# Expert results as a high and a low rounded part, placed by one-pass one-hot products; the h store moved to ScalarE's queue and the final norm's weights loaded after the first item

## The chip, the cores and the metric

One core of one Trainium2 chip. The metric is the device time of one execution in microseconds (us). Three runs of the kernel before gave 1240.72, 1241.27 and 1241.25 us, a median of 1241.25 us. Everything is float32 in and out.

## What is computed

A decoder trunk of two layers on 256 tokens of width 1024, and a final RMSNorm. Layer 0 is sliding-window attention and a dense SwiGLU, layer 1 stick-breaking attention and a mixture of eight experts of which each token takes two:

```python
logits = (t @ router).astype(jnp.float32)
top_vals, top_idx = lax.top_k(logits, TOP_K)
gates = jax.nn.softmax(top_vals, axis=-1)
combine = jnp.sum(one_hot(top_idx, N_EXPERTS) * gates[..., None], axis=1)
out = jnp.zeros_like(t)
for e in range(N_EXPERTS):
    out = out + combine[:, e:e + 1] * swiglu(t, w_gate[e], w_up[e], w_down[e])
```

The weights of the experts are 8 x 3 x 1024 x 3584 float32 values, 352 MB, and each is read from HBM once.

## The kernel before, in words

Every engine has its own instruction stream, and semaphores order them. The attention and dense layers run until about 400 us. Their products take each operand as a rounded high part and a low rest (`F32R`), multiplied in one pass each on TensorE. The expert stage fills the rest, some 830 us, as eight *items*, one for each expert, in the order of `items_ordered`. Items 1 and 7 (`LIGHT`) have 2 chunks of 32 token slots, the six others 3 chunks; these are called light and heavy here. Item 7 runs in a loop with a trip count from data, the others are written out.

An item takes 24 loads of 128 x 3584 float32 (1.835 MB): 8 of the gate, 8 of the up, 8 of the down weights. SyncE's queue (SP) issues them in order into ten buffers (`slots`, in `FILL_ORDER`); a load waits until TensorE is through with the load that held its buffer (`load_used`, line 691). The tenth load's buffer, slot 8, lies on `h` and `free_later`, so that `slot_clear` (line 847) makes it wait for `h_stored`, the landing of the normed rows `h` in `h_dram`, and for the first gather. What is queued behind it on SP waits with it.

TensorE works in float32 here, which it runs as two instructions for each product. `gate_or_up` multiplies 32 token slots with 128 x 448 weights on four column groups; `expert_down` does the same with 128 x 256, and in its middle (after `j == 1`) calls `results_back` (line 2396) for the item before: with a one-hot matrix `place_back` (slots to tokens, made by VectorE in `rows_placed`, line 1709) it sends the previous item's results `y_sb` back to token order in four banks, one for each quarter of the features, on four groups of 32 rows. VectorE adds these banks to `x` (`results_added`). For the last item `last_scattered` (line 2453) does it at the end, in two halves of 128 tokens (`scattered`), and after it `row_added` and the final norm follow.

ScalarE's `item` (line 1217) makes the Silu of the gate, and when the item's down product is complete copies it from its banks to `y_sb` (lines 1222 and 1225) and frees the banks. VectorE's `item` (line 1724) multiplies gate, up and weight, transposes, and ends with the transposed input of the next item and `results_added`. `rows_placed` comes first in the next item's VectorE code, and after the last item once more; before the change it needs nothing from the current down product.

GpSimd's queue (POOL) stores `h` in two halves (line 948) and later gathers each item's rows from `h_dram` (line 955). ScalarE's queue loads the weights of the norms (`load_gain`, line 968): those of the final norm at line 1210, before the first item.

Of the kernel before, what the change touches and what calls it, by code (L numbers as in the profile page):

```python
# [6 lines left out]
F32 = mybir.dt.float32  # L7
F32R = mybir.dt.float32r
# [7 lines left out]
P = 128  # L16
# [387 lines left out]
def build(nc, a):  # L404

    ctx = ExitStack()
    with ctx:
        def sb(name, shape, dt=F32):
            return ctx.enter_context(nc.sbuf_tensor(name, shape, dt))
# [10 lines left out]
        kv_area = free_later[:, TB * D:TB * D + 4096]  # L420
        work = free_later[:, TB * D + 4096:TB * D + 4096 + 4608]

        qT = sb("qT", [P, FT, SEQ])
        consts = sb("consts", [P, C_COLS])
        ones = sb("ones", [P, P])
# [134 lines left out]
        w0 = AREA_SLOTS * SLOT  # L560
        gathered = late_area[:, w0:w0 + DT * CAP].rearrange("p (t s) -> p t s", t=DT)
        w0 += DT * CAP
        place_back = late_area[:, w0:w0 + CHUNKS * SEQ].rearrange("p (c s) -> p c s", c=CHUNKS)
        w0 = split_size + input_size
        hidden_turned = late_area[:, w0:w0 + CHUNKS * SPAN].rearrange("p (c f) -> p c f", c=CHUNKS)
        y_sb = qT[:, 0:CHUNKS, 0:OUT]
        h_rows = qT[:, FT // 2:FT // 2 + CHUNKS, :]
        quad_logits = kv_area[:, D:D + SEQ]
        slot_rows = consts[:, C_SLOT:C_SLOT + CHUNKS]
# [10 lines left out]
        load_full = [sem(f"load_full{n}") for n in range(SLOTS)]  # L580
        loads_used = sem("loads_used")
        scattered = sem("scattered")
        hidden_ready = sem("hidden_ready")
        next_rows_ready = sem("next_rows_ready")
        gathered_ready = sem("gathered_ready")
# [319 lines left out]
        def _(pool):  # L905
# [37 lines left out]
                        full(pool, ("z", n - 2, half))  # L943
                nc.gpsimd.tensor_copy(fail_high[n % 2], soft[n % 2]).then_inc(fail_high_ready, 1)  # L944

            for tb in range(TB):
                pool.wait_ge(h_ready, (tb + 1) * GROUPS)
                pool.dma_start(whole_rows(h_dram, tb * P, (tb + 1) * P), h[:, tb, :]).then_inc(h_stored, 16)
            pool.wait_ge(h_stored, 16 * TB)

            def rows_for_next(i):
# [15 lines left out]
        def _(act):  # L967
# [239 lines left out]

            norm(3, added("wo1"), lambda: (routed_part(1), routed_part(3)))
            nc.scalar.preload_act_table(ACT.Exp)
            load_gain(4)  # L1210

            act.wait_ge(gap_ready, 1)
            nc.scalar.activation(picks[:, 5, :], picks[:, 4, :], ACT.Exp).then_inc(gap_exp, 1)
# [3 lines left out]
            def item(i):  # L1217
                for b in range(2 * chunks(i)):
                    p = full(act, ("g", b), i)
                    freed(nc.scalar.activation(by_rows_of_down(swiglu_part(b)), from_bank(p), ACT.Silu), ("g", b))  # L1220
                p = full(act, ("y", 0), i)
                freed(nc.scalar.copy(y_sb[:, 0:2, :], p.rearrange("p (c n) -> p c n", c=2)), ("y", 0))  # L1222
                if chunks(i) == CHUNKS:
                    p = full(act, ("y", 1), i)
                    freed(nc.scalar.copy(y_sb[:, 2, :], p[:, 0:OUT]), ("y", 1))

            b = full(act, ("first gather", 0))
            freed(nc.scalar.copy(gathered[:, 0:4, :], b[:, 0:4 * CAP].rearrange("p (t s) -> p t s", t=4)), ("first gather", 0))
            for n in range(E - 1):
                item(n)  # L1230
            act.wait_ge(items_ready, 1)
            items = act.value_load(n_items[0:1, 0:1], min_val=E, max_val=PASSES * E)
            with act.Fori(E - 1, items) as i:
# [15 lines left out]
        def _(dve):  # L1249
# [459 lines left out]
            def rows_placed(parts):  # L1709
# [4 lines left out]
                    ins = V.tensor_scalar(place_back[:, c, :], iota, slot_token[:, c:c + 1], None, ALU.is_equal)  # L1714
                ins.then_inc(place_back_ready, 1)

            def results_added(i):

                for q in range(GROUPS):
                    p = full(dve, ("back", q), i).rearrange("p (t n) -> p t n", t=TB)  # L1720
                    part = x[:, :, q * OUT:(q + 1) * OUT]
                    freed(V.tensor_tensor(part, part, p, ALU.add), ("back", q))  # L1722

            def item(i, first=False):
# [28 lines left out]
                                h_rows[:, c, :].rearrange("p (t f) -> p t f", t=DT)).then_inc(gathered_ready, 1)  # L1753
                if not first:
                    results_added(i)

            def row_added(tb, dh):
                first = tb * GROUPS + 2 * dh
# [95 lines left out]
        def _(pe):  # L1854
# [541 lines left out]
            def results_back(i):  # L2396

                pe.wait_ge(place_back_ready, i)
                taken(pe, ("y", 0), i - 1)
                if not isinstance(i, int) or chunks(i - 1) == CHUNKS:  # L2400
                    taken(pe, ("y", 1), i - 1 if isinstance(i, int) else E - 2)
                parts = chunks(i - 1) if isinstance(i, int) else CHUNKS
                outs = [begin(pe, ("back", q), i) for q in range(GROUPS)]
                for tb in range(TB):
                    for c in range(parts):
                        for q in range(GROUPS):
                            ins = mm(outs[q][:, tb * OUT:(tb + 1) * OUT], place_back[quad(q), c, tokens(tb)],
                                     y_sb[quad(q), c, :], (tb, c) == (0, 0), c == parts - 1, skip_group_check=True)
                            if (tb, c) == (TB - 1, parts - 1):
                                filled(ins, ("back", q))  # L2410

            def expert_down(i, begun, k):
                for j in range(GROUPS):
# [39 lines left out]
            def last_scattered(i):  # L2453
                pe.wait_ge(place_back_ready, i + 1)
                for b in range(2 * CHUNKS):
                    taken(pe, ("u", b), i if b < 2 * LIGHT_CHUNKS else E - 2)
                for q in range(GROUPS):
                    taken(pe, ("back", q), i)
                taken(pe, ("y", 0), i)
                taken(pe, "next", i)  # L2460
                for tb in range(TB):
                    for c in range(LIGHT_CHUNKS):
                        for q in range(GROUPS):
                            ins = mm(bank[:, tb * GROUPS + q, 0:OUT], place_back[quad(q), c, tokens(tb)],
                                     y_sb[quad(q), c, :], c == 0, c == LIGHT_CHUNKS - 1, skip_group_check=True)
                    ins.then_inc(scattered, 1)

            keep_clock(("first gather", 1), 1)
# [33 lines left out]
```

## Time and profile before

| | us |
|---|---|
| median of three runs | 1241.25 |
| the profiled execution | 1240.56 |
| its span, first to last instruction | 1238.4 |
| expert stage, first item's matmul to the last | 401.1 to 1230.1 |

The profile is of one execution. Its page gives busy time by engine and by slice, and its views give the chain of work that ended last, the instructions in order of time, the waits, and the DMA share by stretch. PE is TensorE's matmuls, PEld its weight loads, DVE VectorE, ACT ScalarE, POOL GpSimd, SP SyncE; a `q` behind a name is its queue of DMA issues. `x` with a number is the count of instructions in a row. The 2.2 us between the span and the execution's own time lie outside the instructions.

### The profile page before, as it was taken

What the parts mean: (1) busy time and instruction counts of PE and PEld (TensorE: products, weight loads), DVE (VectorE), ACT (ScalarE), POOL (GpSimd) and SP (SyncE); (2) the same over time, 40 slices, a digit from 0 to 9 for tenths busy, and PEclk for the clock granted to TensorE, in tenths of its full rate; (3) what the DMA queues carried; (4) which work ended last, traced back from release to release, by engine and by line L of the source; (5) the groups of instructions that cost most, each with busy time, mean ns of one, the idle gap of its engine ahead of it and who ended that gap; (6) DMA issues with size and microseconds to landing.
All of it is one profiled execution on the core that took longest, in us unless ns stands there. A gap on an engine that the chain in (4) does not pass through costs nothing.

```text
span 1238.4 us, 29207 instructions
## 1 busy us (share of the span) xinstructions
PE 1213.7 (98%) x13484; PEld 724.5 (59%) x13484; DVE 408.0 (33%) x742; ACT 240.4 (19%) x353; POOL 42.5 (3%) x54
## 2 busy tenths in 40 slices
PE   9999999999998999998999999999999999999997
PEld 7888888888876446545444533643463354346344
DVE  6977776667775103012002101300210021021022
ACT  6674434363553010000010010001000100100001
POOL 3000000000110000000000000000000000000000
PEclk9999999999999999999999999999999999999999
DMA  9745654566339999999999999999999999999995
GB/s 321 242 137 191 201 188 136 183 225 205 111 117 350 375 422 424 425 422 424 427 422 424 426 425 423 424 425 422 426 424 419 419 407 405 413 402 410 421 422 214
DMA packets 76634, 424.01 MB, mean 342 GB/s; under 512 B 4806, under 2 KB 38704, under 8 KB 51936
## 3 DMA queue, kind: packets, MB, share of 16 engines
q1 hardware_dynamic: 74448, 416.66, 84.0%
q0 software_dynamic: 1648, 4.40, 0.9%
q8 instruction: 106, 1.74, 0.6%
q10 hardware_dynamic: 416, 1.09, 0.2%
q14 instruction: 16, 0.13, 0.0%
HBM read 420.01 MB, written 2.11 MB: 341 GB/s over the span
## 4 chain that ended last, share of the span: by engine, by line
PE 85%; DMA 7%; DVE 4%; issue 2%; ACT 1%; POOL 1%; SPq 0%; POOLq 0%; DVEq 0%
PE bank L1856 84%; DMA raw_area<-in_moe_w_up 3%; DMA late_area<-in_moe_w_down 3%; DVE free_later L1441 1%; ACT free_later L1093 1%; DMA free_later<-bias_dram 1%; DMA bias_dram<-free_later 0%; DMA x<-in_x 0%; DVE split_area L731 0%; PE bank L1899 0%; DVE peak L1451 0%; DVE free_later L762 0%; POOL split_area L944 0%; POOL free_later L926 0%; PE bank L2096 0%
## 5 line engine op out<-in xcount | busy, mean ns | idle before, releaser
L1856 PE MATMUL bank<-raw_area,late_area 128*32 128x448 f32 (+1 forms) x4292 | 343.4, 465 | 0.0
L1856 PE MATMUL bank<-late_area 128*32 128x448 f32 (+1 forms) x4180 | 329.5, 463 | 4.5 <-DMA late_area<-in_moe_w_down 3.3
L1856 PE MATMUL bank<-split_area 128*128 128x512 f32 (+1 forms) x1848 | 330.9, 339 | 1.1 <-DVE split_area L1340 0.8
L1856 PEld LDWEIGHTS bank<-split_area 128*128 128x128 f32 x1848 | 283.4, 189 | 42.5 <-issue 4.5
L1856 PEld LDWEIGHTS bank<-raw_area,late_area 128*32 128x32 f32 x4292 | 155.3, 110 | 171.9 <-issue 134.4
L1856 PEld LDWEIGHTS bank<-late_area 128*32 128x32 f32 x4180 | 149.6, 109 | 170.3 <-issue 129.2
L1856 PE MATMUL bank<-free_later,late_area 128*32 128x448 f32 (+1 forms) x2088 | 177.3, 468 | 2.9 <-DMA raw_area<-in_moe_w_up 2.1
L731 DVE TENSOR_TENSOR split_area<-raw_area,split_area 128x2048 fp32r<-128x2048 f32 (+1 forms) x56 | 122.8, 2198 | 47.1 <-ACT split_area L709 47.1
L1856 PEld LDWEIGHTS bank<-free_later,late_area 128*32 128x32 f32 x2088 | 77.6, 110 | 87.4 <-issue 68.0
L1735 DVE COPY next_slots<-bank 96x3 f32<-96x3 f32 x8 | 1.3, 157 | 372.0 <-PE bank L1856 372.0
L709 ACT CAST split_area<-raw_area 128x2048 fp32r<-128x2048 f32 (+1 forms) x59 | 107.7, 1833 | 72.8 <-PE bank L1856 70.0
L1222 ACT COPY qT<-bank 128x512 f32<-128x512 f32 x8 | 4.7, 587 | 547.7 <-PE bank L1856 547.7
L1746 DVE SCALAR_TENSOR_TENSOR free_later<-bank,slot_sum,free_later 128x448 f32<-128x448 f32 x44 | 30.1, 684 | 198.7 <-PE bank L1856 193.9
L1220 ACT ACTIVATE free_later<-bank 128x448 f32<-128x448 f32 x44 | 24.0, 544 | 246.5 <-PE bank L1856 246.5
L1722 DVE TENSOR_TENSOR x<-x,bank 128x512 f32<-128x512 f32 x28 | 17.4, 682 | 117.8 <-PE bank L1856 117.8
L955 POOL DMA_INDIRECT qT<-h_dram,next_row x24 | 23.1, 962 | 763.0 <-DVE next_row L1739 758.1
L1512 DVE TENSOR_REDUCE free_later<-bank 128x256 f32<-128x512 f32 x48 | 31.9, 684 | 1.3
L1748 DVE STREAM_TRANSPOSE late_area<-free_later 128x448 f32<-128x448 f32 x44 | 28.4, 646 | 1.5
L1856 PE MATMUL bank<-qT,late_area 32*128 32x256 f32 x352 | 21.3, 383 | 0.8 <-ACT qT L1222 0.8
L1856 PEld LDWEIGHTS bank<-qT,late_area 32*128 32x128 f32 x352 | 17.3, 185 | 4.9 <-issue 4.1
L1706 DVE COPY next_sum<-next_slots 32x3 f32<-32x3 f32 x108 | 17.2, 159 | 1.8
L996 ACT ACTIVATE free_later<-x 128x512 f32<-128x512 f32 x20 | 12.5, 629 | 18.8 <-DVE x L1265 15.0
(198 smaller groups left out, 432.5 us busy)
## 6 DMA issues: line engine op xcount, KB each, us to landing
raw_area<-in_moe_w_gate SPq DMA_DIRECT2D x27, 1792.0 KB, 15.4
late_area<-in_moe_w_down SPq DMA_DIRECT2D x26, 1792.0 KB, 23.7
raw_area<-in_moe_w_down SPq DMA_DIRECT2D x26, 1792.0 KB, 24.2
late_area<-in_moe_w_gate SPq DMA_DIRECT2D x25, 1792.0 KB, 18.1
late_area<-in_moe_w_up SPq DMA_DIRECT2D x25, 1792.0 KB, 20.1
raw_area<-in_moe_w_up SPq DMA_DIRECT2D x25, 1792.0 KB, 18.8
free_later<-in_moe_w_up SPq DMA_DIRECT2D x14, 1792.0 KB, 17.2
free_later<-in_moe_w_gate SPq DMA_DIRECT2D x12, 1792.0 KB, 24.1
```

The source lines that it names most:

```text
L709: nc.scalar.copy(high[n % SPLIT][:, :, 0:c], raw[r][:, :, 0:c]).then_inc(high_done, 1)
L731: nc.vector.tensor_tensor(low[n % SPLIT][:, :, 0:c], raw[n % RAW][:, :, 0:c], high[n % SPLIT][:, :, 0:c].bitcast(F32), ALU.subtract).then_ ...
L955: pool.indirect_dma_start(out=h_rows[:, c, :], out_offset=None, in_=h_dram[:, :], in_offset=bass.IndirectOffsetOnAxis(next_row[c][:, 0:1], ...
L996: nc.scalar.activation(h[:, tb, cols], x[:, tb, cols], ACT.Square, accum_out=sumsq[:, tb, dh:dh + 1]).then_inc(sumsq_ready, 1)
L1093: ins = nc.scalar.activation(s[:, n, c0:c1], s[:, n, c0:c1], ACT.Exp, bias=shift[:, m, tb, n:n + 1], accum_out=row_sum[:, m, tb, n:n + 1])
L1220: freed(nc.scalar.activation(by_rows_of_down(swiglu_part(b)), from_bank(p), ACT.Silu), ("g", b))
L1512: ins = V.tensor_reduce(out[:, s * SEQ:(s + 1) * SEQ], p.rearrange("p (a s) -> p s a", a=2), axis=AX.X, op=ALU.add)
L1706: ins = V.tensor_copy(next_sum[j * QUAD:(j + 1) * QUAD, c, :], next_slots[c * QUAD:(c + 1) * QUAD, :])
L1722: freed(V.tensor_tensor(part, part, p, ALU.add), ("back", q))
L1746: freed(V.scalar_tensor_tensor(hidden_part, from_bank(p), weight, hidden_part, ALU.mult, ALU.mult), ("u", b))
L1748: V.transpose(hidden_turned[:, b // 2, b % 2 * PART:(b % 2 + 1) * PART], swiglu_part(b)).then_inc(hidden_ready, 1)
L1856: return nc.tensor.matmul(out, lhsT, rhs, start=start, stop=stop, **kw)
```

## The change

It does three things.

1. ScalarE copies each item's results rounded to `F32R` (`y_high`); VectorE then subtracts that copy from the bank (`results_low`, at the end of its `item`) into `y_low`, and VectorE, not ScalarE, frees the banks. `place_back` is written as `F32R`. `results_back` and `last_scattered` multiply the one-hot matrix with the high and then the low part, so that each float32 product becomes two one-pass products. `results` lies on the same bytes as `qT`.
2. The two stores of `h` are issued by ScalarE's queue, each when its half of `h` is ready; GpSimd only waits for them.
3. `load_gain(4)` stands behind item 0 in ScalarE's code.

```diff
-        y_sb = qT[:, 0:CHUNKS, 0:OUT]
+        y_high = results[:, 0:CHUNKS, :]
+        w0 = AREA_SLOTS * SLOT + DT * CAP + CHUNKS * SEQ
+        y_low = [results[:, CHUNKS, :], results[:, FT - 1, :], split_area[:, w0:w0 + OUT]]
...
-            for tb in range(TB):
-                pool.wait_ge(h_ready, (tb + 1) * GROUPS)
-                pool.dma_start(whole_rows(h_dram, tb * P, (tb + 1) * P), h[:, tb, :]).then_inc(h_stored, 16)
             pool.wait_ge(h_stored, 16 * TB)
...
             nc.scalar.preload_act_table(ACT.Exp)
-            load_gain(4)
+            for tb in range(TB):
+                act.wait_ge(h_ready, (tb + 1) * GROUPS)
+                act.dma_start(whole_rows(h_dram, tb * P, (tb + 1) * P), h[:, tb, :]).then_inc(h_stored, 16)
...
-                freed(nc.scalar.copy(y_sb[:, 0:2, :], p.rearrange("p (c n) -> p c n", c=2)), ("y", 0))
+                nc.scalar.copy(y_high[:, 0:2, :], p.rearrange("p (c n) -> p c n", c=2)).then_inc(results_high, 1)
                 if chunks(i) == CHUNKS:
                     p = full(act, ("y", 1), i)
-                    freed(nc.scalar.copy(y_sb[:, 2, :], p[:, 0:OUT]), ("y", 1))
+                    nc.scalar.copy(y_high[:, 2, :], p[:, 0:OUT]).then_inc(results_high, 1)
...
                 item(n)
+                if n == 0:
+                    load_gain(4)
...
+            def results_low(i):
+
+                dve.wait_ge(results_high, ahead_of(i, 2, 1) + 1)
+                p = full(dve, ("y", 0), i)
+                for c in range(2):
+                    ins = V.tensor_tensor(y_low[c], p[:, c * OUT:(c + 1) * OUT], y_high[:, c, :].bitcast(F32), ALU.subtract)
+                freed(ins, ("y", 0))
+                if chunks(i) == CHUNKS:
+                    dve.wait_ge(results_high, ahead_of(i, 2, 1) + 2)
+                    p = full(dve, ("y", 1), i)
+                    freed(V.tensor_tensor(y_low[2], p[:, 0:OUT], y_high[:, 2, :].bitcast(F32), ALU.subtract), ("y", 1))
...
                 if not first:
                     results_added(i)
+                results_low(i)
...
                     for c in range(parts):
-                        for q in range(GROUPS):
-                            ins = mm(outs[q][:, tb * OUT:(tb + 1) * OUT], place_back[quad(q), c, tokens(tb)],
-                                     y_sb[quad(q), c, :], (tb, c) == (0, 0), c == parts - 1, skip_group_check=True)
-                            if (tb, c) == (TB - 1, parts - 1):
-                                filled(ins, ("back", q))
+                        for y in (y_high[:, c, :], y_low[c]):
+                            for q in range(GROUPS):
+                                low = y is y_low[c]
+                                ins = mm(outs[q][:, tb * OUT:(tb + 1) * OUT], place_back[quad(q), c, tokens(tb)], y[quad(q), :],
+                                         (tb, c) == (0, 0) and not low, c == parts - 1 and low, skip_group_check=True)
+                                if (tb, c) == (TB - 1, parts - 1) and low:
+                                    filled(ins, ("back", q))
...
```

`last_scattered` is changed in the same way as `results_back`.

## Rows read from the trace of the kernel before

**Rows 1.** The page: TensorE's and the other engines' busy time; DMA share by slice (tenths).
```profile
PE 1213.7 (98%) x13484; PEld 724.5 (59%) x13484; DVE 408.0 (33%) x742; ACT 240.4 (19%) x353; POOL 42.5 (3%) x54
DMA  9745654566339999999999999999999999999995
```

**Rows 2.** Chain that ended last, expert stage: start, us, engine, what, count.
```profile
552.25 33.95 DMA late_area<-in_moe_w_down
...
617.92 38.08 DMA raw_area<-in_moe_w_up
...
656.14 495.16 PE bank L1856 x6784
...
1227.39 0.59 ACT qT L1222
...
1228.10 1.19 PE bank L1856 x16
```

**Rows 3.** Matmuls in order of time at 656 us; brackets: idle before, releaser.
```profile
656.14 1.72 PE L1856 MATMUL bank<-free_later,late_area 128*32 128x448 f32 x8 [2.07 <-DMA raw_area<-in_moe_w_up]
...
660.08 0.95 PE L1856 MATMUL bank<-raw_area,late_area 128*32 128x448 f32 x8
```

**Rows 4.** Matmuls of `results_back` in items 2 and 3, and what starts behind.
```profile
685.10 2.01 PE L1856 MATMUL bank<-qT,late_area 32*128 32x256 f32 x32
687.04 0.63 PE L1856 MATMUL bank<-late_area 128*32 128x256 f32 x7
...
795.72 2.87 PE L1856 MATMUL bank<-qT,late_area 32*128 32x256 f32 x48
798.52 1.72 PE L1856 MATMUL bank<-free_later,late_area 128*32 128x256 f32 x28
```

**Rows 5.** One-pass products of layer 1's first projection, and what starts behind.
```profile
270.73 3.11 PE L1856 MATMUL bank<-split_area 128*128 128x256 f32 x24 [0.32 <-DVE split_area L1340]
273.68 1.03 PE L1899 MATMUL bank<-ident_tile,x 128*128 128x128 f32 x8
```

**Rows 6.** Weight loads of `results_back`: item 1's first eight; all as one group (mean ns).
```profile
571.11 0.31 PEld L1856 LDWEIGHTS bank<-qT,late_area 32*128 32x128 f32 x8 [0.41 <-issue]
...
L1856 PEld LDWEIGHTS bank<-qT,late_area 32*128 32x128 f32 x352 | 17.3, 185 | 4.9 <-issue 4.1
```

**Rows 7.** SP's queue of issues in order of time: loads 9, 23 and 24 (from 0).
```profile
409.07 0.33 SPq L871 DMA_DIRECT2D free_later<-in_moe_w_up  x1
...
464.62 0.33 SPq L875 DMA_DIRECT2D raw_area<-in_moe_w_down  x1
473.04 0.35 SPq L871 DMA_DIRECT2D raw_area<-in_moe_w_gate  x1
```

**Rows 8.** Windows of 1 us; the last two columns are DMA share and GB/s.
```profile
407.00:408.00 1.00, 1.00 (x16) 0.45 (x12) 0.93 (x8) 0.00 (x0) 0.00 (x0) 1.00 0.25 104
...
410.00:411.00 1.00, 1.00 (x16) 0.45 (x12) 0.00 (x0) 0.00 (x0) 0.00 (x0) 1.00 1.18 229
```

**Rows 9.** The second `h` store's issue, both stores' us to landing; the gain load's.
```profile
396.45 0.54 POOL L948 DMA_DIRECT2D h_dram<-free_later  x1 [3.39 <-DVE free_later L1296]
...
DMA to landing us min/median/max: 12.0/12.3/12.6
...
gain_row<-in_final_norm ACTq DMA_DIRECT2D x1, 512.0 KB, 12.2
```

**Rows 10.** VectorE in order of time: `rows_placed` after item 7; a 128x256 copy from a bank.
```profile
1217.51 0.16 DVE L1711 TENSOR_SCALAR slot_token<-slot_sum 128x3 f32<-128x3 f32 x1
...
1217.90 0.62 DVE L1714 TENSOR_SCALAR late_area<-consts,slot_token 128x256 f32<-128x256 f32 x2
...
390.88 0.42 DVE L1652 COPY free_later<-bank 128x256 f32<-128x256 f32 x1
```

**Rows 11.** Windows late in the stage; columns as in rows 8.
```profile
1100.00:1150.00 50.00, 50.00 (x832) 29.37 (x827) 13.55 (x31) 0.00 (x0) 0.00 (x0) 1.00 0.98 402
...
1220.00:1222.00 2.00, 2.00 (x44) 1.21 (x40) 0.00 (x0) 0.00 (x0) 0.00 (x0) 1.00 0.39 159
```

More of the change, by code:

```diff
@@ L421, in build @@
         work = free_later[:, TB * D + 4096:TB * D + 4096 + 4608]
+        with nc.sbuf_tensor("results", [P, FT, SEQ], F32R) as results:
+            pass
         qT = sb("qT", [P, FT, SEQ])
@@ L562, in build @@
         w0 += DT * CAP
-        place_back = late_area[:, w0:w0 + CHUNKS * SEQ].rearrange("p (c s) -> p c s", c=CHUNKS)
+        place_back = split_area[:, w0:w0 + CHUNKS * SEQ].rearrange("p (c s) -> p c s", c=CHUNKS)
         w0 = split_size + input_size
         hidden_turned = late_area[:, w0:w0 + CHUNKS * SPAN].rearrange("p (c f) -> p c f", c=CHUNKS)
-        y_sb = qT[:, 0:CHUNKS, 0:OUT]
+        y_high = results[:, 0:CHUNKS, :]
+        w0 = AREA_SLOTS * SLOT + DT * CAP + CHUNKS * SEQ
+        y_low = [results[:, CHUNKS, :], results[:, FT - 1, :], split_area[:, w0:w0 + OUT]]
         h_rows = qT[:, FT // 2:FT // 2 + CHUNKS, :]
@@ L582, in build @@
         scattered = sem("scattered")
+        results_high = sem("results_high")
         hidden_ready = sem("hidden_ready")
@@ L2462, in last_scattered @@
                     for c in range(LIGHT_CHUNKS):
-                        for q in range(GROUPS):
-                            ins = mm(bank[:, tb * GROUPS + q, 0:OUT], place_back[quad(q), c, tokens(tb)],
-                                     y_sb[quad(q), c, :], c == 0, c == LIGHT_CHUNKS - 1, skip_group_check=True)
+                        for y in (y_high[:, c, :], y_low[c]):
+                            for q in range(GROUPS):
+                                low = y is y_low[c]
+                                ins = mm(bank[:, tb * GROUPS + q, 0:OUT], place_back[quad(q), c, tokens(tb)], y[quad(q), :],
+                                         c == 0 and not low, c == LIGHT_CHUNKS - 1 and low, skip_group_check=True)
                     ins.then_inc(scattered, 1)
```

## The prediction, made before the change was run

> **What bounds the kernel now.** I read the page first: TensorE's matmuls are busy 98% of the span, and the DMA share is full in nearly every slice from the thirteenth on [rows 1]. Two resources are full at once, so shares don't tell which one sets the end; the chain of waits does. It shows two regimes [rows 2]. Up to 656 us it runs through loads that land 34 and 38 us after their issue: there TensorE catches up with the transfers in light item 1 and waits for them, for the last time 2.07 us at 656 [rows 3]. From 656.14 on the chain is TensorE alone, 495 us and on to the copy at 1227.39: heavy items take it longer than their loads take to arrive. So a microsecond of TensorE's work counts after 656 and not before, and a microsecond of transfers counts before 656 and not after. Then comes a tail in series: ScalarE's copy, the last one-hot products, and the final norm [rows 2].
>
> Rate of the loads: those issued at 552.25 and 617.92 land at 586.20 and 656.00 [rows 2]; by the code they are the last of item 1 and the sixteenth of item 2, 16 loads apart. With one item's gather between (0.39 MB, 0.9 us at the 424 GB/s that a load's 1.835 MB in 4.3 us makes) a load takes (69.8 - 0.9)/16 = 4.30 us.
>
> **Results in two parts: the products.** Before, each (token block, chunk) is two sets of four instructions, one per group of rows, so 12 sets in a heavy call and 8 in a light one. Start to next start, a heavy call takes 2.80 us and a light one 1.94 [rows 4], that is 0.233 and 0.243 a set; 256 columns in two passes at the 2.4 GHz level (granted clock 1.00) are 0.213. After, the count of instructions and weight loads stays, and each makes one pass instead of two. The trace of before has no one-pass product on 32 rows. The nearest is the one-pass product of the same 256 columns on all rows, 24 in 2.95 us, 0.123 us each [rows 5], with a weight load of the same 128 columns before each. The bounds are 0.107 (256 columns at 2.4 GHz) and no concurrency of the four groups, 4 x 0.123 = 0.49 a set. I take 0.127, the full-array row plus a few ns of stagger, because the four groups do load weights side by side: eight loads begin and end within 0.31 us although one lasts 0.185 [rows 6]. Heavy: 12 x 0.127 = 1.53, a saving of 1.27; light: 8 x 0.127 = 1.02, a saving of 0.92. Calls after 656 are that in item 2 (for the light item 1) and those in items 3 to 7: 0.92 + 5 x 1.27 = **7.3 us saved**. The call in item 1 lies in the regime of transfers and saves nothing.
>
> The Trainium skill, on its page "TensorE: Matmul & The Clock Gate", in the section on packing small matmuls, says that a weight load overlaps running matmuls only when it goes to other rows of the array. By that rule a group's own load (128 columns, 107 ns by the same page) would be exposed before each pass, an estimate of 0.21 a set and almost no saving; it is the first rival. Rows 5 speak against it, since on the whole array, where every load goes to the rows in use, load and product together take 0.123.
>
> **What hides the new VectorE work.** A subtraction from a bank of 128 x 256 is like the 0.42 us copy [rows 10]; two or three an item, some 1.2 us. `results_low` makes VectorE wait for the end of the item's down product, so queued behind it are the next item's `rows_placed`, `choose` and weights, which before ran in the middle of the down product. TensorE wants those only after the gate, 384 instructions later in a heavy item and 256 in a light one; at the 832 in 50 us of a late stretch [rows 11] that is at least 15 us of cover. The banks that VectorE now frees are wanted there (bank 7) or later. Zero inside the stage; without that cover it would be up to 2 us an item.
>
> **The tail.** After item 7 the cover is gone. Before: copy ends 1227.98, products start 1228.10 [rows 2], `rows_placed` was done at 1218.5. After: copy, two subtractions (0.84 at most, 2 x 0.42), then `rows_placed` (1217.51 to 1218.52, 1.01 us) [rows 10], about 1.7 us later in all. The first half of `last_scattered`, 1.19 us for 4 sets, could lose 4 x 0.11 = 0.4. But TensorE would have idled 2.5 us by then, and after 2.07 us of idleness at 656 its instructions took 1.72 us for eight instead of the 0.95 of a few microseconds later, as at half the clock [rows 3], so I expect this stage at half clock and no saving. The second half lies behind VectorE's additions. **1.7 us lost**, bounds 1.2 and 2.1.
>
> **The store of h.** Load 9 goes out at 409.07, when the second half of `h` has landed, 396.45 + 12.6 [rows 7, 9]; the DMA share has fallen to 0.25 by 407 and rises again at 410 [rows 8]. So the store costs some 3 us of transfers. On ScalarE's queue the gain load of the same size, issued at about the same time, took 12.2 [rows 9]: the queue changes 0.4. The Trainium skill, page "DMA: Bandwidth & Descriptors", section "Issuing engines are not separate DMA queues", says that issuing from another engine saves issue time alone; by it the last rival below would hold. What helps more is that the gain load no longer competes: 0.52 MB, 1.24 us. I take the restart 1.6 us earlier, with bounds of 0.4 (the queue alone) and 3 (no gap at all).
>
> Not all of that arrives. Loads 9 to 23 are 15 x 4.30 + 0.9 = 65.4 us of transfers from 410.2, to 475.6; load 24 can't be issued before TensorE frees its buffer at 473.04 [rows 7] and starts 1.1 us later. The margin is 1.5 us: the gain is at most that. And the gain load itself now comes behind item 0, in the regime of transfers, and costs its 1.24 us there. **Net 0.3 us gained** at 656 (bounds 0.8 lost, if the restart moves by 0.4, and 0.9 gained, if a load takes 1% longer than 4.30 and the margin so is 0.6 larger). ScalarE issues the stores where it waited for `h` for the gain load before, so nothing new is queued behind that wait but one issue more, ahead of the exponential of the gates; GpSimd loses two issues and keeps its wait.
>
> **Sum.** -7.3 + 1.7 - 0.3 = -5.9 us, on the profiled execution's 1240.56 (span 1238.4 and 2.2 around it) 1234.7; that execution is 0.7 below the median of 1241.25, on which the sum gives 1235.4. I forecast **1235.4 us**, between the ends 1233 (sets at 0.107: 12 x 0.126 x 5 + 1.0 = 8.6 saved, tail 1.2, store 0.9) and 1238 (end set by transfers, below).
>
> **Rivals.**
> - *Transfers set the end again.* The last loads stream until about 1221 [rows 11], and the last one is wanted by the last 64 instructions, 16 sets of 0.23 before the copy at 1227.39, from 1223.7: a margin of 2 with the landing. A faster TensorE frees buffers earlier, but DMA has little idle time to give: 402 of 424 GB/s in 1100 to 1150 [rows 11] is 2.6 us, and earlier stretches have less. If the transfers move forward by only 3, the end moves by 3 + 2 instead of 7.3: 1241.25 - 5.0 + 1.4 = 1237.7. For it: both are full. Against: TensorE waits for nothing in the last 570 us.
> - *Weight loads exposed*, 0.23 a set as now: -0.3 + 1.7 = +1.4, 1242.6. Against it rows 5 and 6.
> - *The four groups don't run side by side in one-pass products.* Then a set is 4 x 0.123 = 0.49 and 68 sets (8 + 60) after 656 take 17.4 us more, the tail 1 more: about 1261, slower. The point from which it decides: with 1.4 us lost elsewhere, the change loses from 0.213 us a set on, and over 0.2% from 0.250. Against it rows 4: the two-pass products of the same shapes run four at once.
> - *The store lands no earlier*: restart 0.4, so 0.8 lost: 1236.5, inside the forecast's range.
>
> **How the numbers follow.** Forecast with its ends 64%, transfers at the end 14%, exposed loads 9%, no concurrency 5%; 8% for a wait not seen here, half of it within 0.2% and half slower. Measurement tells 0.2%, 2.5 us, from no change. Faster is 64 + 14 = 78, same 9 + 4 = 13, slower 5 + 4 = 9 in 100. The range for 8 in 10 reaches from 1232.5 to 1240.5: forecast and transfers, with 2 us for what adds to them.
>
> **What the profile would show.** `results_back` at 1.5 us for 48 instructions in heavy items; load 9 issued near 407.5; the wait at 656 about as long as now; from the copy to the last products 2.4 us instead of 0.7, with `rows_placed` in between. The forecast is wrong if a set takes over 0.2 us, if TensorE waits for loads after 1150, or if VectorE's subtractions hold up a gate or an up product.

## The result, and the profile after

The kernel after takes 1243.12 us (median of 22 runs), the kernel before 1241.04 (22 runs): a ratio of 1.0016, 95% interval 1.0010 to 1.0021. That is 2.1 us slower, just under the 0.2% that counts as a change here; the forecast was 5.9 us faster, with a range that ended at 1240.5. The profiled execution of after has a span of 1241.2 us, against 1238.4.

The products themselves came out nearly as forecast. Matmuls of after in order of time, `results_back` in item 1 (heavy call) and item 2 (light call), the wait at 656, and item 7; brackets give the idle time before and what ended it:

```profile
571.90 0.87 PE L1875 MATMUL bank<-results,split_area 32*128 32x256 f32 x20
...
573.53 0.84 PE L1875 MATMUL bank<-raw_area,late_area 128*32 128x256 f32 x10
...
656.88 0.96 PE L1875 MATMUL bank<-free_later,late_area 128*32 128x448 f32 x8 [2.03 <-DMA raw_area<-in_moe_w_up]
...
684.17 1.22 PE L1875 MATMUL bank<-results,split_area 32*128 32x256 f32 x32
685.32 0.64 PE L1875 MATMUL bank<-late_area 128*32 128x256 f32 x8
...
1189.08 0.96 PE L1875 MATMUL bank<-free_later,late_area 128*32 128x448 f32 x8 [1.27 <-DMA raw_area<-in_moe_w_up]
...
1206.85 3.66 PE L1875 MATMUL bank<-late_area 128*32 128x256 f32 x64 [1.51 <-DMA late_area<-in_moe_w_down]
...
1223.95 3.66 PE L1875 MATMUL bank<-raw_area,late_area 128*32 128x256 f32 x64 [1.47 <-DMA raw_area<-in_moe_w_down]
1231.29 1.23 PE L1875 MATMUL bank<-results,split_area 32*128 32x256 f32 x32 [3.68 <-issue]
```

A heavy call takes 573.53 - 571.90 = 1.63 us and a light one 1.15, against 2.80 and 1.94 [rows 4]. But TensorE, which waited for no load after 656 before, now waits for seven of them in item 7, the last one included; waits for loads after 1150 were one of the prediction's own signs of being wrong. The chain that ended last says it in one piece more than before [rows 2] (start, us, what):

```profile
618.71 38.04 DMA raw_area<-in_moe_w_up
656.88 488.02 PE bank L1875 x6740
1145.39 42.47 PE bank L1875 x453
1188.01 35.90 DMA raw_area<-in_moe_w_down
1223.95 3.71 PE bank L1875 x64
1230.08 1.21 issue
```

TensorE's own stretch from 656 is 488.02 us instead of 495.16: 7.1 us were won by 1145. Only 5.5 of them are the products'. The same piece of the chain of two runs described below, of e3 (no split) and of e7 (with the split):

```profile
656.72 493.48 PE bank L1857 x6784
```

```profile
656.15 489.71 PE bank L1873 x6759
```

After the wait at 656 the granted clock fell in before and in e7, and did not in after and in e3 (the last section has the windows). Like compared with like, the split saves 495.16 - 489.71 = 5.45 and 493.48 - 488.02 = 5.46; the clock is the other 1.7.

Then the chain passes through the last load, issued at 1188.0 and landed at 1223.9. Before, that load was issued at 1194.4 and landed at 1223.5. Issued 6.4 us earlier, it landed 0.4 us later: the transfers had nothing to give. Windows of 2 us of after (the last two columns are DMA share and GB/s) show how the stream ends:

```profile
1210.00:1212.00 2.00, 2.00 (x60) 1.51 (x52) 0.00 (x0) 0.00 (x0) 0.00 (x0) 1.00 1.00 417
1212.00:1214.00 2.00, 2.00 (x44) 1.20 (x40) 1.83 (x4) 0.00 (x0) 0.00 (x0) 1.00 0.86 358
1214.00:1216.00 2.00, 1.44 (x28) 0.67 (x24) 0.65 (x2) 0.00 (x0) 0.00 (x0) 1.00 0.49 208
1216.00:1218.00 2.00, 2.00 (x44) 1.17 (x38) 0.00 (x0) 0.00 (x0) 0.00 (x0) 1.00 0.54 229
1218.00:1220.00 2.00, 1.39 (x28) 0.61 (x24) 0.00 (x0) 0.00 (x0) 0.00 (x0) 1.00 0.49 202
1220.00:1222.00 2.00, 2.00 (x44) 1.23 (x40) 0.00 (x0) 0.00 (x0) 0.00 (x0) 1.00 0.40 165
```

For 8 us the share is one half while TensorE waits for loads: half of the 16 DMA engines are done with everything, the others still work. The trace records 16 completions for each load, one from each DMA engine, which has moved eight rows of 14,336 bytes by then. Their times (us), for load 8, load 136 and the last load, number 191, of the kernel after, and the last load before:

```
after 8    406.1 406.1 406.2 406.2 406.3 406.3 406.4 406.4 | 406.5 406.9 407.0 407.0 407.6 408.1 409.3 409.5
after 136  966.6 966.7 966.9 967.0 967.2 967.3 968.0 969.9 | 978.6 978.6 978.7 978.8 978.8 980.5 980.7 981.1
after 191  1213.6 1213.7 1213.7 1213.8 1214.5 1214.5 1214.7 1214.7 | 1221.5 1221.7 1221.8 1223.0 1223.1 1223.2 1223.5 1223.9
before 191 1219.9 1219.9 1220.0 1220.0 1220.1 1220.4 1220.7 1221.0 | 1221.7 1221.8 1221.9 1222.3 1222.7 1223.0 1223.1 1223.5
```

Eight engines run ahead and eight fall behind: 3 us apart at load 8, 14.5 at load 136. A load is there when its last engine is. From load 8 to the last, the late engines take (1223.9 - 409.5) / 183 = 4.45 us a load in both kernels. They are not slow all the time: from one load to the next it is 4.29 to 4.30 us in the median for each of the 16 completions in order; the lag comes in steps. The early ones come to wait for buffers late in the stage, before more than after (load 144 was issued 1.3 us after its first engine was through with load 143, in after 1.7 us ahead of that), which is why the last load's completions lie closer together there although the last of them came at about the same time.

The tail is longer too. ScalarE, VectorE and TensorE of after in order of time, from the last down product's copy on:

```profile
1227.68 0.59 ACT L1226 CAST results<-bank 128x512 fp32r<-128x512 f32 x1 [57.42 <-PE bank L1875]
...
1228.39 0.76 DVE L1728 TENSOR_TENSOR results<-bank,results 128x256 fp32r<-128x256 f32 x2 [13.74 <-ACT results L1226]
1229.06 0.16 DVE L1717 TENSOR_SCALAR slot_token<-slot_sum 128x3 f32<-128x3 f32 x1
...
1229.45 0.61 DVE L1720 TENSOR_SCALAR split_area<-consts,slot_token 128x256 fp32r<-128x256 f32 x2
...
1231.29 1.03 PEld L1875 LDWEIGHTS bank<-results,split_area 32*128 32x128 f32 x32 [4.15 <-issue]
...
1232.09 1.88 DVE L1779 TENSOR_TENSOR x<-x,bank 128x512 f32<-128x512 f32 x3 [2.02 <-PE bank L1875]
```

From the copy's start to the products' start it is 3.61 us, before 0.71 [rows 2]. VectorE is done at 1230.06; the 1.21 us behind it are "issue" in the chain: in `last_scattered` TensorE's waits for the banks stand behind its wait for `place_back`, and are worked off one by one only then: eleven waits from 1230.11 to 1231.20, about 0.1 us each.

So the loss of the profiled pair is two terms: the last load lands 0.44 later (1223.91 for 1223.47), and from there to the end it is 17.30 us instead of 14.97, 2.33 more. Together 2.8.

### The profile page after: what moved, and what is told of

The parts are those of the page before. It is cut to its first block, busy times and chain, and to the rows that moved or that the text cites. A ratio compares the mean times of both kernels' runs of the same rounds, so it can differ in the third digit from the quotient of the medians.

```text
span 1241.2 us, 29244 instructions
## 1 busy us (share of the span) xinstructions
PE 1206.3 (97%) x13484; PEld 719.2 (58%) x13484; DVE 416.8 (34%) x764; ACT 240.3 (19%) x353; POOL 41.4 (3%) x52
## 4 chain that ended last, share of the span: by engine, by line
PE 82%; DMA 10%; DVE 4%; issue 2%; ACT 1%; POOL 1%; DVEq 0%; POOLq 0%; SPq 0%
PE bank L1875 81%; DMA raw_area<-in_moe_w_up 3%; DMA raw_area<-in_moe_w_down 3%; DMA late_area<-in_moe_w_down 3%; DVE free_later L1447 1%; ACT free_later L1095 1%; DMA free_later<-bias_dram 0%; PE bank L1918 0%; DMA bias_dram<-free_later 0%; DVE split_area L736 0%; DVE peak L1457 0%; DVE free_later L767 0%; POOL split_area L949 0%; POOL free_later L931 0%; PE bank L2115 0%
## 5 line engine op out<-in xcount | busy, mean ns | idle before, releaser
L1875 PE MATMUL bank<-split_area 128*128 128x256 f32 (+2 forms) x1896 | 334.4, 337 | 1.1 <-DVE split_area L1346 0.8
L1875 PEld LDWEIGHTS bank<-split_area 128*128 128x128 f32 (+1 forms) x1896 | 285.8, 189 | 42.5 <-issue 4.5
L1226 ACT CAST results<-bank 128x512 fp32r<-128x512 f32 x8 | 4.7, 586 | 547.9 <-PE bank L1875 547.9
L1728 DVE TENSOR_TENSOR results<-bank,results 128x256 fp32r<-128x256 f32 x16 | 6.1, 420 | 138.0 <-ACT results L1226 138.0
L1875 PE MATMUL bank<-results,split_area 32*128 32x256 f32 x304 | 12.0, 287 | 3.7 <-issue 3.7
```

Source lines behind the costliest of these rows:

```text
L1875: return nc.tensor.matmul(out, lhsT, rhs, start=start, stop=stop, **kw)
```

## The experiments

Theory A: in the kernel before, the stream of loads and TensorE ended together, and the landing of the last load, set by the late DMA engines, sets the end; the change pays for a longer tail and gets nothing for the faster products. Theory B: TensorE's chain sets the end, as forecast, and the change loses its gain through something it does itself. Each kernel's last landing (its sixteenth completion), what follows it and the span, from its profiled execution:

```
                              last load landed   from there to the end   span     median, before beside it
before                             1223.47              14.97             1238.44
after                              1223.91              17.30             1241.21   1243.12, 1241.04
e1_no_back                         1223.55              14.82             1238.37   1240.61, 1241.2
e2_split_only                      1223.70              17.21             1240.91   1244.20, 1241.2
e3_store_and_gain_only             1223.55              14.81             1238.36   1240.63, 1241.2
e4_short_tail_gain_last            1222.54              15.20             1237.75   1239.57, 1241.2
e5_fewer_down_products             1220.67              15.49             1236.16   1238.48, 1241.24
e6_extra_rows_on_eight_engines     1227.31              17.34             1244.65   1247.22, 1241.24
e7_short_tail                      1223.39              15.20             1238.59   1240.49, 1241.24
e8_store_by_scalar_gain_last       1221.83              15.21             1237.04   1239.57, 1241.24
e9_narrow_down_products            1224.28              16.50             1240.78   1241.85, 1240.86
e10_split_down_products            1257.09              21.06             1278.15   1279.96, 1240.86
e11_before_lighter_stream          1219.40              14.93             1234.33   1235.85, 1240.99
e12_after_lighter_stream           1211.55              17.20             1228.74   1231.49, 1240.99
```

**No one-hot products at all, in the kernel before.** `results_back` is cut to 8 products of 8 columns an item, so the expert results of items 0 to 6 are not placed.

```diff
-                for tb in range(TB):
-                    for c in range(parts):
-                        for q in range(GROUPS):
-                            ins = mm(outs[q][:, tb * OUT:(tb + 1) * OUT], place_back[quad(q), c, tokens(tb)],
-                                     y_sb[quad(q), c, :], ...
+                for q in range(GROUPS):
+                    for tb in range(TB):
+                        ins = mm(outs[q][:, tb * OUT:tb * OUT + 8], place_back[quad(q), 0, tokens(tb)],
+                                 y_sb[quad(q), 0, 0:8], ...
```

> The kernel before, with results_back cut to 8 products of 8 columns that keep its signals: the one-hot products that send items 0 to 6 back to token order are left out. TensorE loses about 2.6 us of work in each heavy item and 1.8 in the light one, some 15 us after 656 us. Theory A (the stream of expert loads sets the end, through the slowest of the 16 DMA engines that each load waits for): the last down load still lands at about 1223 us, TensorE waits for it, and the time stays within 1 us of the kernel before. Theory B (TensorE sets the end after 656 us, as the prediction had it, and transfers only from a smaller gap on): the time falls by 7 us or more, to 1234 or less.

Measured: 1240.61, ratio 0.9999 (0.9989 to 1.0008). More than the change saves was taken from TensorE and nothing came off. Its chain, as in after, goes through the last load:

```profile
1140.47 42.47 PE bank L1856 x453
1183.08 40.47 DMA raw_area<-in_moe_w_down
1223.59 3.71 PE bank L1856 x64
```

Item 7 starts at 1140.47, 11 us earlier than before; the last load, issued 11.3 earlier, lands at 1223.55. Theory B falls.

**Parts alone.** The split alone on the kernel before, and the store and the gain alone:

> The changed kernel with the store of h back on GpSimd's queue and the final norm's weights loaded before the first item, as in the kernel before: the split of the results alone. Theory A (stream sets the end): nothing is gained in the stage, and the tail behind the last load grows by what its trace showed, 4.4 us instead of 1.9 from the last down product to the first addition to x; so 2.5 us slower than the kernel before, about 1243.5. Theory B (products gain about 6 us before the last item, as the changed kernel's trace shows, and the moved loads take it back): 1235 to 1238.

Measured: 1244.20, ratio 1.0023 (1.0013 to 1.0032).

> The kernel before with the two stores of h on ScalarE's queue and the final norm's weights loaded after item 0, and no split. Theory A: the stream restarts 0.7 to 1.6 us earlier and carries the 0.5 MB of the norm's weights (1.2 us) inside; the end moves by their difference, between 0.5 us earlier and 0.5 us later: 1240.5 to 1241.5. Theory B (moved loads take back what the split gains): 3 to 6 us slower than the kernel before.

Measured: 1240.63, ratio 1.0000 (0.9990 to 1.0009). The whole loss is the split's, and lies in its tail (17.21 behind the last landing). Store and gain move nothing that shows in the time: against before, the mean of the late eight completions of load 24 comes 1.0 us earlier (481.6 for 482.6), and that of load 40, behind the gain load, 0.6 later (554.4 for 553.8).

**The tail, and the gain's place.** In e7 `rows_placed` of every item, not of the last one alone, moves into the item itself, before its subtractions, and TensorE takes its waits for the banks first. In e4 the gain of the final norm is also loaded after the last item, behind the stream. In e8 the gain's place is that of e4, on the kernel before with the store on ScalarE's queue.

```diff
                 if not first:
-                    rows_placed(range(chunks(i - 1) if isinstance(i, int) else CHUNKS))
...
                     results_added(i)
+                rows_placed(range(chunks(i) if isinstance(i, int) else CHUNKS))
                 results_low(i)
...
-                taken(pe, ("y", 0), i)
                 taken(pe, "next", i)
+                taken(pe, ("y", 0), i)
...
-                if n == 0:
-                    load_gain(4)
...
+            load_gain(4)
             k = len(NORMS) - 1
```

> The changed kernel with two places mended: VectorE makes place_back of an item before it takes up the item's results (rows_placed ahead of results_low, in the item itself), and the final norm's weights are loaded behind the last item instead of behind item 0. Theory A: the tail loses the 1.0 us of rows_placed and the 1.2 us between it and TensorE's start, and the stream loses 1.2 us: 3.4 us below the changed kernel, about 1239.7. Theory B (transfers matter only in the light last item): the tail's 2.2 us alone, about 1240.9.

Measured: 1239.57, ratio 0.9988 (0.9978 to 0.9998).

> The changed kernel with the end alone reordered: the last item's one-hot rows are placed before the low parts are made, and TensorE takes the waits for the other banks ahead of the wait for the low parts. Theory A (the last load's landing sets the start of the tail, and the tail is 2.5 us longer than before): the 1.2 us of waits and one of the two steps of VectorE leave the path, 1241.0 to 1241.5, span about 1239. If the change's loss lay in the products, 1243.

Measured: 1240.49, ratio 0.9995 (0.9986 to 1.0005); 2.6 below after, half a microsecond more than expected. The products now start 1.52 us behind the copy's start, as e7's trace shows:

```profile
1227.16 0.58 ACT L1226 CAST results<-bank 128x512 fp32r<-128x512 f32 x1 [55.89 <-PE bank L1873]
...
1228.68 1.22 PE L1873 MATMUL bank<-results,split_area 32*128 32x256 f32 x32 [1.58 <-DVE results L1728]
```

> The kernel before with h stored by ScalarE's queue and the final norm's weights loaded after the last item, no split. Theory A (the stream of loads, by its slowest DMA engine, sets the end): the 512 KB of the gain leave the stream, 32 KB on each engine, about 1.2 us: 1239.5 to 1240. If the end is TensorE's, the gain's place is worth nothing: 1240.6 as with the gain behind the first item.

Measured: 1239.57, ratio 0.9987 (0.9977 to 0.9997). Taking 512 KB out of the stream brings the last load forward by 1.7 us (1223.55 in e3, 1221.83 here) and the time by 1.1. These two kernels are the fastest that compute everything, by little. With the split or without, bytes taken out of the stream moved the end, but not by the same way. In e4 the chain passes through the last load. In e8 it doesn't: TensorE waits for a load for the last time at 654.73, 1.4 us earlier than before, and is alone from there; the last load lands 0.5 us before it is wanted.

**Lighter stream.** If A is right, the products' saving is real and only hidden. Both kernels, with one byte in 48 of the stream left out (half of the sixth gate load of items 1 to 7, whose products then use old weights):

```diff
+                        if m == 5 and not (isinstance(i, int) and i == 0):
+                            slot, src = slot[:, 0:SLOT // 2], src[:, 0:SLOT // 2]
                         sp.dma_start(slot, src).then_inc(arrived, 16)
```

> The kernel before, with the sixth gate load of every item but the first cut to half of its columns (1 byte in 48 of the stream left out, so part of the results is computed from old weights). The slowest DMA engine's 4.43 us a load becomes 4.34 on the mean, so the stream can run about 15 us ahead by the end and no longer sets it. Theory A (transfers and TensorE ended together in the kernel before): only the waits near 552, 586, 618 and 656 us shrink and the rest is TensorE's chain, 1235 to 1240. If the stream alone had set the end, the whole 15 us would come off: 1226.

Measured: 1235.85, ratio 0.9956 (0.9940 to 0.9973). From 653.66 on its chain is TensorE's work alone.

> The changed kernel with the same cut of the stream. Theory A (the products' saving is real on TensorE and was only hidden by the stream): it comes out below the kernel before with the same cut by the forecast's own terms with the tail as measured, 7.3 + 0.3 - 2.5 = 5 us, and TensorE has no wait for a load in the last item. Rival (the products' saving is not TensorE's path at all): 2 us above it, as in the kernels as they are.

Measured: 1231.49, ratio 0.9927 (0.9911 to 0.9944). With the stream out of the way the change gains 4.4 us (5.6 between the two spans), where 5 were expected. Of e12 the waits of TensorE after 600 us:

```profile
PE bank L1877 <- issue: 4.1, 2, 3.6
PE bank L1877 <- DMA raw_area<-in_moe_w_down: 0.3, 1, 0.3
```

It waits 0.3 us for one load; the 3.6 are the tail's.

**Why half of the engines fall behind.** Theory C: they also carry the fetches of TensorE's instructions. Theory D: they are slower for another reason. One DMA queue of the profile carries only instructions; the page of after, and of e5, which leaves out three of the seven spans of every down product (its results lack them):

```profile
span 1241.2 us, 29244 instructions
...
q8 instruction: 106, 1.74, 0.6%
```

```profile
span 1236.2 us, 25020 instructions
...
q8 instruction: 89, 1.46, 0.5%
```

```diff
                     for s, c in order:
...
                         cols = slice(c % 2 * OUT, (c % 2 + 1) * OUT)
+                        if s in (1, 4, 5):
+                            continue
```

> The changed kernel with three of the seven spans of the down products left out on TensorE (its output lacks them); loads, their order and their waits stay. In the trace of the changed kernel one queue carries only instruction fetches, 85 packets of 16 KB between 410 and 1223 us, 6.5 us apart while the down products run and 11.5 us apart elsewhere, and the 16 landings of one load drift apart by about 1.55 us every 70 us. Theory C (fetches of TensorE's instructions hold up half of the 16 DMA engines, and the last of the 16 sets every load): about 2.5 packets fewer per item, 20 in all, 20 / 8 engines x 1.55 us = 3.9 us less lag, so the last load lands about 4 us earlier and the time is about 1239. Theory D (the slow half is slow for a reason that has nothing to do with TensorE's instructions): the last load lands at about 1224 as before, 1243 within 0.5, however much work TensorE loses. If TensorE set the end at all, it would come out far below both.

Measured: 1238.48, ratio 0.9978 (0.9968 to 0.9987). 17 fetches fewer; 17 / 8 x 1.55 = 3.3 us, and the last load lands 3.24 us earlier than in after, with all loads unchanged. (The medians, each against the kernel before beside it and less what follows the landing, say 3.0.) D falls, but less work on TensorE could have done it as well as fewer instructions. The control, e9, keeps every instruction and cuts the columns of the same products to a quarter (those results are not computed):

```diff
+                            wide = OUT // 4 if s in (1, 4, 5) else OUT
+                            some = slice(c % 2 * OUT, c % 2 * OUT + wide)
-                            ins = mm(out[quad(q), cols], ..., w[part][:, c0:c0 + OUT],
+                            ins = mm(out[quad(q), some], ..., w[part][:, c0:c0 + wide],
```

> The control to the run that left out three of seven spans of the down products: here the same products keep their instructions and lose only columns (64 instead of 256, so part of the results is not computed). TensorE has less work by about the same amount, and as many instructions to fetch as the changed kernel. Theory C (instruction fetches delay half of the DMA engines): 106 fetches as in the changed kernel, the last load lands at 1223.9 within 0.5, time 1243 within 0.5. Rival (TensorE's reading of the weights, or its work, slows the transfers): about three quarters of the 3.2 us that leaving out the products gave, last load at 1221.5, time about 1240.5.

Measured: 1241.85, ratio 1.0009 (1.0000 to 1.0019). 106 fetches, and the last load at 1224.28, as late as in after. By the medians, as above, the landing is 0.3 earlier than in after. The time is 0.65 below the expected range; the products behind the last load are narrower (16.50 us to the end for 17.30). So it is the number of instructions that the late engines pay for, not TensorE's work.

> The changed kernel with the same three of seven spans of the down products each issued as two instructions of 128 columns in place of one of 256: the same work in more instructions. Theory C: as many fetches more as leaving them out took away, 17, on eight engines, 2.1 each at 1.55 us: the last load lands 3.3 us later, at about 1227.2, time about 1246.4. Rival (lag without regard to instructions): 1223.9 and 1243. Should TensorE itself fall behind, its waits for loads in the last item vanish and the trace shows it; then the landing of the loads up to item 5 still tells the lag.

Measured: 1279.96, ratio 1.0321 (1.0304 to 1.0338), 123 fetches. The same work in 4224 more instructions is too slow for TensorE; between 420 and 1224 us it waits for one load, 1.0 us, and sets the pace of the stream, so that this run tells nothing about the lag. Nor does the landing of the earlier loads: load 40 is already 5.2 us behind that of after, counted from load 9, with two fetches more. What the run does show is where TensorE's time went: into waits that stand as "issue".

```profile
PE bank L1875 <- issue: 33.3, 35, 1.7
...
690.66 0.83 PE L1875 MATMUL bank<-late_area 128*32 128x256 f32 x9 [1.60 <-issue]
```

Of 29 such idle times of 0.6 us and more behind 410 us, 27 end 1.2 to 1.6 us after an instruction fetch has ended (the one shown: fetch to 689.27, product at 690.66). In e9, whose narrow products also take less time for each instruction, it is 20 of 23. In after no idle time ends so. That TensorE waits there for its own instructions is read from this order in time, not tested.

> The changed kernel with 15 further transfers of 8 rows of 14,336 bytes each, from the expert weights into spare memory, issued by ScalarE's queue in items 1 to 5 (three each); nothing waits for them but the end. A load gives each of 16 engines 8 such rows in 4.25 us, 0.53 us a row. If a transfer of eight rows falls on the eight DMA engines that finish their part of each load early, it costs nothing: 1243 within 0.5. If on the eight late ones, 15 x 0.53 = 8 us: 1251. If all sixteen share it, half of that: 1247. A theory by which the stream is limited by its total bytes gives 15 x 115 KB = 0.94 loads, 4 us, 1247, too.

```diff
+                if 1 <= n < 6:
+                    for k in range(3):
+                        r = ((n - 1) * 3 + k) * 8
+                        act.dma_start(spare[r:r + 8, :], a["moe_w_gate"][0][n:n + 1, r:r + 8, :]...).then_inc(spare_done, 16)
                 item(n)
```

Measured: 1247.22, ratio 1.0051 (1.0035 to 1.0068), the last load 3.4 us later. The trace has 240 packets of 7168 bytes for it: each row was halved and all sixteen engines shared the eight rows. So it does not tell the early engines from the late ones, but it prices a byte on the late ones: 15 half rows, 0.27 us each, are 4.0, and none of it was hidden.

**Where the fetches run.** No record names the engine of a packet, but packets can be strung together: while the stream is full, a row starts 3 or 4 ns before the row ahead of it on the same engine ends, and eight rows lie between two completions. Followed in this way to the next completion, 76 of the 84 fetches of after between 412 and 1212 us could be placed, 69 of them among the late eight completions of a load. Of 774 rows drawn at random and placed alike, 368 were among the late eight, about half. The price shows too: a fetch takes 1.07 us in the median, and the row behind it 1.03 instead of 0.54, so that one engine loses 1.07 + 0.49 = 1.56 us, the 1.55 of the expectation. The 59 fetches between loads 8 and 136, over eight engines, are 11.5 us each; the means of the late and of the early eight drifted 10.5 apart.

What stays open: why the fetches go to these eight engines. A stream that gives these eight engines fewer bytes was not tried.

The Trainium skill, page "Runtime: NRT & Kernel Launch", section "Instruction fetch mechanics", says that an engine's instructions are refilled in blocks of 16 KiB, 256 instructions, by a DMA queue of its own, and calls the cost mostly hidden. Packets of 16,384 bytes and 4224 instructions for 17 fetches agree. Hidden it was from TensorE in after, not in e10 and e9; and for the loads that share the engines it was 3.24 x 8 / 17 = 1.5 us for each fetch, on one engine.

## Why the prediction was wrong

**The step that failed** is the first: "from 656.14 on the chain is TensorE alone ... so a microsecond of TensorE's work counts". It was true of what ended last in the kernel before, and by 0.2 us: the last load landed at 1223.47 and was wanted from 1223.7. With TensorE faster, the landing set the end, and it came no earlier. The rival "transfers set the end again" had the right mechanism and the wrong price. It put the end of the stream at 1221, because the DMA share was 0.39 from 1220 to 1222 [rows 11], a margin of 2 us; a share of 0.39 was the late half of the engines still at work (the first eight had completed by 1221.0, the last at 1223.5). And it took 402 of 424 GB/s from 1100 to 1150 [rows 11] for 2.6 us that transfers could move forward; that idle time was the early engines' (load 168: 7.3 us behind load 167 at the first completion, 4.29 at the last). Both are means over 16 engines. The 4.30 us a load of the forecast is what a load takes without a fetch; over the stage the late engines needed 4.45. With a margin of 0.2 and nothing to move, that rival gives the tail's loss and no gain: slower, which is what happened. The completions of the last load were in the trace and would have told it.

**Products.** 12 sets in 1.63 us are 0.136 a set, against the 0.127 taken; calls after 656 save 0.79 + 5 x 1.17 = 6.6 instead of 7.3. The chain up to item 7, which has all of these calls but the last, shows 5.5 of it where the clock is alike. Right in kind and nearly in size; worth nothing here, and worth 4.4 from e11 to e12, the tail's loss taken off.

**Exposed weight loads; no concurrency.** Both rivals fall with 0.136 a set. The rule of the Trainium skill's page "TensorE: Matmul & The Clock Gate", in its section on packing small matmuls, by which the loads would have been exposed, does not hold for these products.

**VectorE's new work** was hidden inside the stage, as said: TensorE waits for VectorE nowhere between 658 and 1228 us of after.

**The tail** was mis-sized: 1.7 forecast, 2.33 measured, and from the copy to the products 3.61 us instead of the 2.4 named as its sign. The steps on VectorE were right (two subtractions, then `rows_placed`). What was not seen is the 1.2 us of waits on TensorE's queue behind the one for `place_back`. Against it, the products ran at full speed, 32 in 1.23 us at a granted clock of 1.00 after an idle time of 3.68, where half clock was forecast; that gave back some 0.4 (0.80 from the first product to the first addition; before, 1229.31 - 1228.10 = 1.21).

**The store and the gain.** The `h` stores took 11.2 us to land instead of 12.3 [rows 9]. Load 9 went out at 408.39, 0.68 earlier than before [rows 7], though the second store was issued 0.6 later in this execution (397.1): 1.3 earlier counted from that issue, where 1.6 was taken. The cap of 1.5 us from the buffer of load 24 was not there: that load was issued at 473.04, with the last completion of load 23 only at 479.0. It was the gain load that took the lead back, in e3 as shown, and a little more: the wait at 656 ended 0.7 later in after (656.88 for 656.14), where 0.3 earlier was forecast. That the gain in the stream costs its bytes was right: 1.24 forecast, 1.1 to 1.7 measured from e3 to e8.

## What to carry to other kernels

A load is there when the slowest of its sixteen DMA engines is, so read the first and the last of its completions before calling a DMA share below 1 a reserve; a mean over 16 engines hid two halves up to 14.5 us apart here. Where TensorE and the stream are both full, the margin is the landing of the last load against its first use, and speeding up one of them earns about that and no more. Then bytes and instructions are the same currency: 512 KB out of the stream, or 17 instruction blocks, moved this end, and 11 us of TensorE's work did not.

## What the runs showed of the hardware that was not expected

- Eight of the 16 DMA engines lag by some 1.5 us every 70 us in a stream of equal loads, and the lag follows the number of TensorE's instructions (106 fetches: last landing 1223.9 and 1224.3; 89: 1220.7). One fetch of 16,384 bytes costs the engine that carries it 1.56 us.
- Where TensorE's instructions are short, it idles behind the fetches (e10: 33.3 us in 35 waits, nearly all of the long ones 1.2 to 1.6 us behind the end of a fetch).
- The granted clock did not always fall after the wait at 656, and the length of the wait does not tell: it fell behind 2.07 us in before, 2.09 in e7, 2.08 in e4 and in e8, and stayed at 1.00 behind 2.03 in after, 2.16 in e2, 2.40 in e1 and 2.52 in e3. Where it fell to the lower of its two levels (1.2 GHz), it cost 1.7 us. Windows of before, then of after, column PEclk (third from the end):

```profile
656.00:658.00 2.00, 1.86 (x12) 0.72 (x16) 0.00 (x0) 0.00 (x0) 0.00 (x0) 0.54 1.03 437
658.00:660.00 2.00, 2.00 (x16) 0.63 (x12) 0.59 (x1) 0.00 (x0) 0.00 (x0) 0.60 1.02 424
```

```profile
654.00:656.00 2.00, 0.85 (x12) 0.05 (x4) 0.00 (x0) 0.00 (x0) 0.00 (x0) 1.00 0.98 416
656.00:658.00 2.00, 1.12 (x12) 0.50 (x16) 0.00 (x0) 0.00 (x0) 0.00 (x0) 1.00 1.03 437
```

- A row of weight loads and one-pass products on four groups of 32 rows runs at 0.136 us a set of four; at 256 columns of 2.4 GHz it would be 0.107.
